# Turning x on TensorE in the first stage, and the mixers' outputs by DMA through DRAM

### Which function is being tuned?

```python
def layer(x):
    x = layer_norm(ALPHA * x + 0.5 * (silu(x @ w13_gate) * (x @ w13_up)) @ w2)          # first FFN
    q, k, v, hq, hf, hi, hg = split(x @ w_in)
    oa = rms_norm(window_attention(q, k, v, sink, alibi)) * attn_g                      # 512 channels
    oh = rms_norm_per_head(hgrn2(silu(hq), 1 - f, hi, log f)) * hgrn_g * silu(hg)       # 512 channels
    x = layer_norm(ALPHA * x + concat(oa, oh) @ w_out)                                  # the mixer
    return layer_norm(ALPHA * x + 0.5 * swiglu(x, w13b, w2b))                           # second FFN
```

### Which lines change?

In passes 0 to 4, x of the next pass is loaded by GpSimd's DMA, converted on the way, into two SBUF buffers (xb0, xb1); TensorE turns a block after each block's projection down and ScalarE copies it out. Only the last conversion of x to xbf is left. In the mixer, SyncE stores oan and orb to mxd in DRAM, waits for the store, and reads them back turned into mixT; orb of blocks 2 and 3 is still turned by TensorE. In the last unit the outputs of blocks 2 and 3 are cast by ScalarE and turned by TensorE for the tail, instead of a store and a DMA transpose.

```diff
+    mxd = scr("mxd", [2, NT, 512])
+    xb0 = sb("xb0", [128, D], BF16)
...
@@ tensor @@
+        def x_tr_p1(key):
+            if key in XBUF:
+                b = XBUF[key][0]
+                x_tr(key, xbs[b], d_xb[b], key)
...
-                elif j == 0 and c == 0:
-                    e.wait_ge(d_xt[i % 2].h, d_xt[i % 2]["x", i, 4])
...
                     down(("P", i, "d", m, h), hTp, m, h, ...)
+                x_tr_p1(("x", i + 1, m))
...
         def out_mm(u, m):
-            e.wait_ge(a_t.h, a_t["mt", u, m])
+            e.wait_ge(d_mta.h, d_mta[u, m])
+            if m > 1:
+                e.wait_ge(a_t.h, a_t["mt", u, m])
...
+                    if h == 0 and kc == 4 and m < 2:
+                        e.wait_ge(d_mto.h, d_mto[u, m])
...
             w = who(u, s, 11)
-            if w:
+            if w and w[1] > 1:
                 mix_tr(*w)
...
@@ gpsimd @@
+        def load_xb(key):
+            b, src_, prev = XBUF[key]
+            if prev is not None:
+                e.wait_ge(p_t.h, p_t[prev])
+            e.dma_start(out=xbs[b][:], in_=src_).then_inc(d_xb[b].h, d_xb[b].t(key))
...
@@ sync @@
-        def x_tiles(i):
...
+        def mix_store(sig_, name, half, src_, u, m):
+            r0 = urow(u, "M", m)
+            e.wait_ge(v_m.h, v_m[u, name, m])
+            e.dma_start(out=mxd[half, r0:r0 + 128, :], in_=src_).then_inc(sig_.h, sig_.t((u, m)))
+
+        def mix_turn(sig_, done, half, u, m):
+            r0 = urow(u, "M", m)
+            e.wait_ge(sig_.h, sig_[u, m])
+            if u:
+                pu, pm = (u, m - 1) if m else ((u - 1, 3) if u > 1 else (0, 0))
+                e.wait_ge(p_d.h, p_d[pu, "wo", pm, 1])
+            e.dma_start_transpose(out=mixT[:, 4 * half:4 * half + 4, :], in_=mxd[half, r0:r0 + 128, :]).then_inc(done.h, done.t((u, m)))
...
+                mo = who(u, s, 11) if u or s != 18 else (0, 0)
+                ma = who(u, s, 10) if u or s != 17 else (0, 0)
+                for n in loads[:1]:
+                    ring_load(n)
+                if mo and mo[1] < 2:
+                    mix_store(d_mxo, "orb", 1, orb[:], *mo)
+                    mix_turn(d_mxo, d_mto, 1, *mo)
+                for n in loads[1:]:
+                    ring_load(n)
+                if ma:
+                    mix_store(d_mxa, "oan", 0, oan[ma[1] % 2][:], *ma)
+                    mix_turn(d_mxa, d_mta, 0, *ma)
```

More of the change, by code:

```diff
@@ L272, in program @@
     d_w2c = [sig(f"d_w2c{i}", 16) for i in range(4)]
-    d_cx = [sig(f"d_cx{i}", 16) for i in range(2)]
-    d_xt = [sig(f"d_xt{i}", 16) for i in range(2)]
+    d_xb = [sig(f"d_xb{i}", 16) for i in range(2)]
+    d_cx = sig("d_cx", 16)
+    d_mxa = sig("d_mxa", 16)
+    d_mxo = sig("d_mxo", 16)
+    d_mta = sig("d_mta", 16)
+    d_mto = sig("d_mto", 16)
+    d_xt = sig("d_xt", 16)
     d_x1t = [sig(f"d_x1t{i}", 16) for i in range(2)]
@@ L389, in bc @@
         return ap.unsqueeze(len(ap.shape)).to_broadcast(list(ap.shape) + [n])
-    XC = [(640 * k + 512, 640 * k + 1152) for k in range(4)] + [(3072, 3584), (3584, 4096)]
+    XB_LOAD = []
+    for i in range(1, NP1):
+        for m in range(5):
+            XB_LOAD.append((("x", i, m), xin, P1B[i][m]))
+    for m in range(4):
+        XB_LOAD.append((("x", 5, m), xin, urow(0, "F", m)))
+    XBUF = {}
+    for n, (key, src_, r0) in enumerate(XB_LOAD):
+        XBUF[key] = (n % 2, src_[r0:r0 + 128, :], XB_LOAD[n - 2][0] if n >= 2 else None)
+    xb1 = at_off("xb1", P1OFF + 93952, [128, D], BF16)
+    xbs = (xb0, xb1)
     BANK = {}
@@ L473, in phase1 @@
                         x_tr(("x", 0, m), x0r[m], v_m, ("x0", m), m)
-                if j == 0 and i == 0:
+                if j == 0:
                     e.wait_ge(a_t.h, a_t["x", i, 2 if c == 0 else 4])
-                elif j == 0 and c == 0:
-                    e.wait_ge(d_xt[i % 2].h, d_xt[i % 2]["x", i, 4])
                 if i == 0 and c == 0:
@@ L558, in fill @@
                 if s == 6:
-                    if u < 2:
-                        d = d_xt[(5 + u) % 2]
-                        e.wait_ge(d.h, d["x", 5 + u, 3])
+                    if u == 0:
+                        e.wait_ge(a_t.h, a_t["x", 5, 3])
+                    elif u == 1:
+                        e.wait_ge(d_xt.h, d_xt["x", 6, 3])
                     else:
@@ L633, in mix_tr @@
             bank(TB, a_t, ("mt", u, m))
-            e.wait_ge(v_m.h, v_m[u, "oan", m])
-            for c in range(4):
-                e.transpose(psb[TB][:, c * 128:(c + 1) * 128], oan[m % 2][:, c * 128:(c + 1) * 128], identb[:])
             e.wait_ge(v_m.h, v_m[u, "orb", m])
@@ L740, in sample_steps @@
                 i.then_inc(p_m.h, p_m.t((0, "o", 0)))
-            if s == 18:
-                mix_tr(0, 0)
             if s == 21:
@@ L757, in tail @@
                 e.wait_ge(d_x2t[m].h, d_x2t[m][8])
[L758 to L761, removed]
+            c2(0)
+            c2(1)
+            x_tr(("x2", 8, 2), xb0, a_m, ("xc", 8, 2))
+            c2(2)
+            c2(3)
+            x_tr(("x2", 8, 3), xb0, a_m, ("xc", 8, 3))
+            e.wait_ge(a_t.h, a_t["x2", 8, 3])
             for n in range(4, len(TAILORD)):
@@ L811, in phase1 @@
                 silu(("P", i, "g", j, c), ("P", i, "u", j, c), silp, 320)
[L812 to L818, removed]
+            for m in range(5 if i < 4 else 4):
+                if i < 4:
+                    dst = Xp[(i + 1) % 2][:, :, m * 128:(m + 1) * 128]
+                else:
+                    dst = Xu[1][:, :, m * 128:(m + 1) * 128]
+                ev_x(("x", i + 1, m), dst)
+                if i == 4 and m == 3:
+                    use(SET_EXP)
+                    e.wait_ge(d_cst[0].h, d_cst[0][0])
+                    e.activation(out=esink[:], in_=esink[:], func=AF.Exp).then_inc(a_m.h, a_m.t("esink"))
+                    e.wait_ge(v_m.h, v_m["lb0"])
+                    e.activation(out=lbv[:, 0:4], in_=lbv[:, 0:4], func=AF.Exp).then_inc(a_m.h, a_m.t("lb"))
+                    use(SET_SILU)
         def copy_d(key, dst, src):
@@ L933, in square_a @@
             e.wait_ge(v_m.h, v_m[u, "oa", m])
+            if u > 1 or m > 1:
+                pu, pm = (u, m - 2) if m > 1 else (u - 1, m + 2)
+                e.wait_ge(d_mxa.h, d_mxa[pu, pm])
+            elif u == 1 and m == 0:
+                e.wait_ge(d_mxa.h, d_mxa[0, 0])
             e.activation(out=oan[m % 2][:], in_=E[0][:], func=AF.Square, accum_out=ssa[:, 0:1]).then_inc(a_m.h, a_m.t((u, "sa", m)))
@@ L953, in prompt_first @@
             w = who(u, s, 12)
-            if w:
+            if w and w[1] > 1:
                 key = ("mt",) + w
-                pu, pm = (w[0], w[1] - 1) if w[1] else ((w[0] - 1, 3) if w[0] > 1 else (0, 0))
-                e.wait_ge(p_d.h, p_d[pu, "wo", pm, 1])
-                ev_x(key, mixT[:])
+                e.wait_ge(p_d.h, p_d[w[0], "wo", w[1] - 1, 1])
+                e.wait_ge(p_t.h, p_t[key])
+                e.copy(out=mixT[:, 4:8, :], in_=psb[TB][:, 512:1024].rearrange("p (k t) -> p k t", k=4)).then_inc(a_t.h, a_t.t(key))
             w = who(u, s, 7)
@@ L961, in prompt_first, with cast @@
                 square_a(*w)
+        def cast(u, m, prev):
+            b = ROWI[u, "M", m][0]
+            e.wait_ge(v_r.h, v_r[(u, "M", m), "B"])
+            if prev is not None:
+                e.wait_ge(p_t.h, p_t[prev])
+            e.copy(out=xb0[:], in_=row[b][:]).then_inc(a_m.h, a_m.t(("xc", u, m)))
         def prompt_exps(u, s):
@@ L1007, in sample @@
                 square_o(0, 0)
-            if s == 19:
-                ev_x(("mt", 0, 0), mixT[:])
         def fill(u, s):
@@ L1026, in tail @@
             e.wait_ge(d_st[4].h, d_st[4][8, "F", 2])
+            cast(8, 2, None)
             for n, (j, c) in enumerate(TAILORD):
@@ L1029, in tail @@
                 silu(("T", "g", j, c), ("T", "u", j, c), tg, 320)
+                if n == 1:
+                    ev_x(("x2", 8, 2), Xp[0][:, :, 384:512])
+                    cast(8, 3, ("x2", 8, 2))
+                if n == 3:
+                    ev_x(("x2", 8, 3), Xp[0][:, :, 512:640])
         use(SET_SILU)
@@ L1221, in gate_o @@
                 pu, pm = (u, m - 1) if m else (u - 1, 3)
-                e.wait_ge(p_t.h, p_t["mt", pu, pm])
+                if pm > 1:
+                    e.wait_ge(p_t.h, p_t["mt", pu, pm])
+                else:
+                    e.wait_ge(d_mxo.h, d_mxo[pu, pm])
             for h in range(4):
@@ L1397, in row_load @@
             e.wait_ge(d_st[b].h, d_st[b][prev])
-            if has_b(prev):
+            if prev in LAST2:
+                e.wait_ge(a_m.h, a_m[("xc", prev[0], prev[2])])
+            elif has_b(prev):
                 e.wait_ge(d_sb[b].h, d_sb[b][prev])
@@ L1411, in program @@
     WOK = (4, 5, 0, 1, 2, 3, 6, 7)
+    LAST2 = ((8, "M", 2), (8, "M", 3))
     def has_b(key):
-        return key[0] != "T" and (len(key) == 2 or key[1] == "M" or key[0] < 2)
```

(37 more changed lines are left out.)

### What did one profiled run look like?

The page is one execution under the profiler, slowest core; times in us unless marked ns, Lnnn a source line. Parts: engine busy times, 40 slices in busy tenths (PEclk is TensorE's granted clock), DMA queues, the critical chain, the costliest instruction groups (busy, mean ns, idle before and its releaser), DMA issues.

```text
span 2613.2 us, 42406 instructions; the slowest of 8 cores (2543.1 to 2613.2 us)
## 1 busy us (share of the span) xinstructions
PE 2473.5 (95%) x14496; PEld 1311.7 (50%) x14496; DVE 1189.8 (46%) x2083; ACT 766.0 (29%) x1273; POOL 388.9 (15%) x564
## 2 busy tenths in 40 slices
PE   6999988999958899999999999999999999999898
PEld 4747555565634444444444444444444444444573
DVE  1242321414114445474475564664654744745524
ACT  1102011010111514425425334344254263253120
POOL 1020110201002021130120120210301201201201
PEclk9999999999979999999999999999999999999999
DMA  9999996673999795468545754554654466454531
GB/s 159 181 161 124 245 112 65 134 84 89 85 50 244 206 277 167 150 152 291 172 139 167 190 159 152 160 174 140 167 172 154 131 189 174 131 174 142 174 106 57
DMA packets 222270, 405.05 MB, mean 155 GB/s; under 512 B 118144, under 2 KB 136704, under 8 KB 219520
## 3 DMA queue, kind: packets, MB, share of 16 engines
q1 hardware_dynamic: 189776, 297.24, 44.4%
q0 software_dynamic: 32288, 105.10, 22.2%
HBM read 340.77 MB, written 118.23 MB: 176 GB/s over the span
## 4 chain that ended last, share of the span: by engine, by line
PE 79%; DMA 6%; another core or an unknown queue 5%; issue 4%; SPq 2%; DVE 2%; ACT 1%; POOL 1%; POOLq 0%; DVEq 0%; ACTq 0%
PE ps L446 21%; PE ps L450 20%; PE ps L461 19%; PE ps L496 7%; PE ps L649 4%; PE ps L507 4%; DMA scr_w13a<-W13R 2%; DMA row<-xin 1%; SPq L1653 1%; PE ps L580 1%; DMA xs<-xin 1%; PE ps L593 1%; SPq L1773 1%; DMA row<-wout 1%
## 5 line engine op out<-in xcount | busy, mean ns | idle before, releaser
L446 PE MATMUL ps<-Xu,ring 128*128 128x512 bf16 x1584 | 379.8, 383 | 18.5 <-ACT qT L822 7.9
L450 PE MATMUL ps<-Xu,ring 128*128 128x512 bf16 x1584 | 375.4, 380 | 0.0
L461 PE MATMUL ps<-Wbig,hT 128*128 128x512 bf16 x1584 | 353.4, 380 | 0.0
L450 PE MATMUL ps<-Xp,W13R 128*128 128x320 bf16 x1760 | 286.0, 307 | 48.3 <-issue 48.3
L446 PE MATMUL ps<-Xp,W13R 128*128 128x320 bf16 x1760 | 285.9, 307 | 17.0 <-issue 6.7
L1090 DVE TENSOR_TENSOR hTp<-silp,ps 128x320 bf16<-128x320 f32 x220 | 106.6, 488 | 428.9 <-PE ps L450 428.9
L461 PE MATMUL ps<-Wbig,hTp 128*128 128x512 bf16 x1320 | 287.7, 381 | 3.5 <-DMA Wbig<-w2a 3.5
L799 ACT ACTIVATE silp<-ps 128x320 f32<-128x320 f32 x220 | 96.4, 438 | 660.6 <-PE ps L446 651.0
L1090 DVE TENSOR_TENSOR hT<-tg,ps 128x512 bf16<-128x512 f32 x198 | 136.1, 687 | 313.4 <-PE ps L450 272.6
L450 PEld LDWEIGHTS ps<-Xu,ring 128*128 128x128 bf16 x1584 | 155.6, 98 | 189.0 <-issue 3.8
L446 PEld LDWEIGHTS ps<-Xu,ring 128*128 128x128 bf16 x1584 | 149.9, 98 | 192.5 <-issue 30.4
(11 more groups left out here) (168 smaller groups left out, 2352.1 us busy)
## 6 DMA issues: line engine op xcount, KB each, us to landing
ring<-scr_w13b SPq DMA_DIRECT2D x176, 512.0 KB, 3.8
ring<-scr_win SPq DMA_DIRECT2D x92, 512.0 KB, 4.7
ring<-scr_w13a SPq DMA_DIRECT2D x44, 512.0 KB, 4.4
x1d<-row SPq DMA_DIRECT2D x33, 512.0 KB, 3.7
row<-x1d POOLq DMA_DIRECT2D x33, 512.0 KB, 4.8
x2d<-row SPq DMA_DIRECT2D x33, 512.0 KB, 5.5
row<-x2d POOLq DMA_DIRECT2D x33, 512.0 KB, 4.6
y<-row SPq DMA_DIRECT2D x33, 512.0 KB, 5.1
```

The source lines that it names most:

```text
L446: i = e.matmul(P[:, 0:hi - lo], lhsT=W[:, o + kc * 256:o + kc * 256 + 128], rhs=X[:, kc, lo:hi], start=(kc == 0), stop=(kc == 7))
L450: i = e.matmul(P[:, 0:hi - lo], lhsT=W[:, o + kc * 256 + 128:o + kc * 256 + 256], rhs=X[:, kc, lo:hi], start=(kc == 0), stop=(kc == 7))
L461: i = e.matmul(P[:], lhsT=H[:, j, m * 128:(m + 1) * 128], rhs=Wbig[:, j * 1024 + h * 512:j * 1024 + (h + 1) * 512], start=(j == 0), stop=( ...
```

### What were the times without the change?

| what | value |
|---|---|
| three timed runs | 2592.67, 2600.78, 2691.37 us (median 2600.78) |
| profiled execution | 2614.74 us; span of its slowest core (7) 2613.2 us |
| spans of cores 0 to 7 | 2550.3, 2581.3, 2580.6, 2545.5, 2586.2, 2564.3, 2543.1, 2613.2 us |
| core 7, busy | PE 2473.5 us (95%), DVE 46%, ACT 29%, POOL 15% |
| core 7, 330 to 720 us | PE 362.12 us busy, granted clock 0.96, DMA share 0.80 |
| core 3, 330 to 720 us | PE 386.31 us busy, granted clock 1.00, DMA share 0.63 |
| core 7, 720 to 780 us | PE 30.93 us busy, granted clock 0.74, DMA share 1.07 |
| core 7, 880 to 2440 us | PE 1540.59 us busy, DMA share 0.59 |

### What happened to the run time?

New time over old: 0.9921, so faster.

The changed kernel takes 2577.23 us (median of 22 runs) against 2603.08 us for the kernel before (22 runs): a ratio of 0.9921, 95% interval 0.9898 to 0.9945. It is faster by 0.8%, where 1.8% had been forecast.

What follows compares the result with a forecast made beforehand. The prediction took TensorE to bound the kernel, busy 2473.5 of 2613.2 us on the slowest core. Its terms summed as 2600.8 + 0.8 - 45 - 5 - 3 + 6 = 2555 us, range 2530 to 2592.

Steps and rivals of the forecast that it cites:

- TensorE's own work hardly moves: Whole kernel: transposes of x and the tail added, 200 taken away in the mixers; balance of +8, +0.8 us.
- The stalls of the first stage go, about 45 us of the slowest core: First stage: TensorE's 48.3 us of waits without a visible releaser, beside DMA transposes of x, taken as gone; -45 us.
- Weights arrive 3 us earlier: Start of the kernel: weights arrive earlier, -3 us.
- The tail gains 5 us: Tail: the 8.2 us wait for x2b loses its store and DMA turn, gains cast, turn and eviction; -5 us.
- The mixers' longer way costs 6 us, "mostly hidden": Mixers: store and turn, about 9 us, before the projection out, against one to two steps of about 8 us; +6 us.
- The strongest way to no gain: SyncE waits for 50 stores with ring weight loads queued behind; 1 us each reaching TensorE gives about 2605 us.

### Why the forecast had the sign right and the size wrong

**The main cause.** The change is two changes of opposite sign. In the first stage it removes DMA transposes that, beside the conversions, kept TensorE's instructions from arriving; in the mixers it sends the outputs over a way by DRAM that is too long for the place it has in SyncE's order. With the mixers alone put back on TensorE the kernel took 2548 to 2552 us, where the changed kernel takes 2574.2 and the kernel before about 2600 (2595 by the ratio, 2603 by its median): the first stage and the tail are worth about 50 us, and the mixers cost about 24 us of it. The forecast had the first stage and the tail at 33 us, with the added transposes counted in, and the mixers at a gain of 13 us, a cost of 6 against 19 us of transposes saved.

**TensorE's own work hardly moves: right.** The change adds 208 transposes of x (15.9 us busy) and keeps 64 of the mixers' 264 (6.2 us, against 2 x 12.8 us before), in all 3.5 us less, where 0.8 us more had been forecast.

**The stalls of the first stage go, about 45 us of the slowest core: right in kind, too small.** The last projection up started at 710.2 us instead of 781.0 on the slowest core, 70.8 us earlier in the profile. From the times: about 50 us gained without the mixers' part, plus 15.9 us of transposes that were paid, less 6.3 us of the tail, gives about 60 us where the forecast had 45 + 3. Two things were left out. The 3520 products with W13R stood idle for 65.3 us before, whatever they waited for, and 3.7 us after. And they ran slower after the stalls: 571.9 us busy on that core, against 555.0 us on the core that was almost free of stalls and 552.5 us in the changed kernel. The clock shows it: TensorE stood still from 727 to 756 us, and its granted clock was 0.50 from 740 to 760 us and 0.90 from 760 to 770 us, so the first products after the stall ran at half clock. The mechanism behind the stall was not named in the forecast. It is, as far as the traces tell, the fetching of instructions: in a stall of 41.8 us on one core, 36 us passed with 822 small packets of DMA transposes and not one of instructions, and each stall over 10 us ended within about 2 us of the one instruction packet in it. With the conversions of x alone put back no core stalled; with the transposes put back too, and no matmul reading what they delivered, TensorE stood still for up to 29.3 us at a time on six of eight cores.

**Weights arrive 3 us earlier: not seen.** On the slowest core TensorE waited 8.0 us for W13R and the first weights down before, and 8.3 us after.

**The tail gains 5 us: right.** It measured 6.3 us.

**The mixers' longer way costs 6 us, "mostly hidden": the step that failed.** The 24 us that it costs come after saving about 19 us of transposes on TensorE (2 x 12.8 - 6.2), so the way itself costs about 43 us, not 6. Of that, the slowest core shows 28.9 us of waiting for the turned output, one wait per unit of 512 rows, at block 1. The rest is the clock: the products with Wout, unchanged in number, took 133.7 instead of 119.3 us, single ones 634 instead of 379 ns. The forecast added the store and the turn (9 us) and set them against one to two steps of 8 us. Three things were off, seen in one such place. The two took 5.5 + 5.1 = 10.6 us there; the time between the output being ready and being needed was 1232.5 - 1222.2 = 10.3 us, near the short end of what was forecast; and the store left 3.6 us late, because SyncE first waited for the landing of the other half's store and then issued that half's turn and a load of the ring. 3.6 + 10.6 - 10.3 = 3.9 us, of which the first four products with the half already there hide about 1; the wait was 2.8 us.

**The strongest way to no gain: named, but in another place.** The forecast feared that SyncE's waits for each store would hold up the ring's weights. They held up its own next store instead: moving the first half's store and turn one step earlier, with nothing else changed, let the six cores with a full clock finish at 2525 to 2532 us and the kernel at 2535 us at best. With only block 1's second half turned by TensorE it took 2538 to 2540 us. TensorE's waits for the ring's weights stayed at 0.6 to 5.2 us a core in all, against 0 to 2.6 us before.

**The range** of 2530 to 2592 us held the time, since the first stage and the tail gave some 10 to 20 us more than forecast and so made good a part of the 37 us by which the mixers missed; that is luck, and the ratio of 0.982 behind it did not hold: 0.9921 was measured.

### What carries over to other kernels?

Judge a round trip through DRAM against the one interval between "ready" and "needed", and count from when the queue's engine gets to issue it, not from when the data is ready: one wait for a landing in an in-order queue delays every issue behind it. When an engine stands still and nothing releases it, look at the instruction queue's packets in that stretch; many small packets of DMA transposes beside large conversions can starve it, even when nobody waits for the transposed data. A long way that is a loss in one place can be a gain one step earlier: here it went from 24 us slower than transposes on TensorE to some 5 to 15 us faster in two of three runs. And when a change has several parts, put each back alone before judging the sum: here a gain of about 50 us and a loss of about 24 us hid behind a result of 0.8%.

### What did the runs show of the hardware that was not expected?

- Instructions share the DMA engines with everything else: no instruction packet in 36 us while the transposes' packets took 101.5% of 16 engines' time by the profile's account, and TensorE idle for 41.8 us. With the transposes gone from the first stage the slowest core had 1.5 us of such idle time in the whole span.
- The conversions suffered as well: one of w13b took 58.3 us to land beside the transposes (core 1 before, issued between 380 and 445 us), and the four of the changed kernel between 335 and 450 us took 7.9 us in the median.
- A wait of 2.8 us was followed by some 3 us in which the granted clock was 0.50 to 0.70 and 12 products took 4.44 us; at the rate of others (16 in 3.62 us) they would take 2.7, so that the short wait cost 1.7 us more than it shows.
